# First run's output and query moved ahead of the second group's power products; gate rows in the first carries; eleven weight slots and ten row slots

### What is the reference?

```python
z = rmsnorm(h, g_mix) @ w_in
conv_val, conv_gate, rwkv_in, gate_logits = split(z)
y_a = conformer_conv(conv_val, conv_gate, ...)          # 31 taps, layer norm, silu, @ w_conv_out
y_b = rwkv7_mix(rwkv_in, ...)                           # recurrence over the tokens, 8 heads of 64
gate_a, gate_b = split(sigmoid(gate_logits))
h = h + (gate_a * y_a + gate_b * y_b) @ w_o             # "output"
# peer_ffn, for x = rmsnorm(h, g_ffn)
q = (x @ w_q).reshape(tokens, 8, 2, 128)                # "query"
s = einsum('thcd,hcnd->thcn', q, sub_keys)              # "scores"
best_s, e = top 16 of the 16 x 16 sums of the two top 16 lists, per head   # "selection", 128 experts a token
act = gelu(einsum('td,ted->te', x, expert_u[e]))        # "dots"
h = h + einsum('te,ted->td', softmax(best_s) * act, expert_v[e])           # "values"
return rmsnorm(h, g_final)
```

### What does the change do?

The second group's power products are written behind and between the first run's output, query and scores, which follow its state steps; the eight state steps of the first group stand before most of the products. The first half of the gate rows is computed in the first carries. The sigmoid of the gates is one instruction for both halves. Queries are turned, copied and waited for by half. The list of weight slots has eleven slots instead of ten, the reloads for the second run are seven instead of eight, and the gathered rows have ten slots instead of twelve. Banks and scratch places are assigned anew. In the first group, the order of stack and power products is changed.

```diff
-        own_slots.append(ring_flat[:, TW:TW + PAIR * TW])
+        own_slots += [ring_flat[:, TW:TW + PAIR * TW], carve(scratch0, PAIR * TW)]
-        SLOTS = 12
-        row_ring = carve(scratch0, SLOTS, D)
+        SLOTS = 10
+        row_ring = carve(scratch0 + PAIR * TW, SLOTS, D)
-        first_slots = (0, 1, 0, 1) + (2, 3, 4, 5, 6, 0, 1, 7) + (9, 8) + (2, 3, 4, 5, 6, 0, 1, 7, 9, 8, 2, 3, 4, 5)
-        again = [BRANCH2, BRANCH2 + 1, O["out"], O["out"] + 1] + [O["query"] + n for n in range(4)]
-        own_loads = list(zip(once + in_pass[0] + again, first_slots + (1, 7, 9, 8, 1, 7, 9, 8)))
+        first_slots = (0, 1, 0, 1) + (2, 3, 4, 5, 6, 9, 0, 1) + (7, 8) + (2, 3, 4, 5, 6, 9, 0, 1, 7, 8, 2, 3, 4, 5)
+        again = [BRANCH2, BRANCH2 + 1, O["out"], O["out"] + 1] + [O["query"] + n for n in range(3)]
+        own_loads = list(zip(once + in_pass[0] + again, first_slots + (10, 0, 1, 7, 10, 0, 1)))
+                elif s == 9:
+                    sp.wait_ge(tiles_used, N_TILES)
                 else:
-                    sp.wait_ge(conv_summed, 4)
+                    sp.wait_ge(app_ready[0], 8)
```

TensorE, from the first carries on:

```diff
             pe.wait_ge(tm_ready, 8)
+            own_gates(0, KD)
             pe.wait_ge(y_split, 2)
+            pe.wait_ge(gate_sig, 1)
             carry_values(0, 0)
             carry_values(0, 1).then_inc(carry_sum, 1)
             pe.wait_ge(f_ready, 4)
+            pe.wait_ge(g_ready, 2)
+            recur(0)
             grams(1, 1, "lt")
+            recur(1)
             grams(1, 1, "l")
-            pe.wait_ge(g_ready, 2)
-            grams(1, 0, "lt")
-            grams(1, 0, "l")
-            value_product(1, 1)
-            first_power(1, 1)
-            first_turned(1, 1)
+            recur(2)
             pe.wait_ge(conv_summed, 5)
             conv_sum(0)
-            recur(0)
+            recur(3)
+            grams(1, 0, "lt")
+            recur(4)
+            own_gates(KD, KD + 4)
+            recur(5)
+            own_gates(KD + 4, 2 * KD)
+            grams(1, 0, "l")
+            recur(6)
+            conv_sum(1)
+            value_product(1, 1)
+            recur(7)
+            first_power(1, 1)
+            state_out(0)
+            first_turned(1, 1)
+            group_mean(0)
             value_product(1, 0)
-            recur(1)
-            own_gates(0)
-            recur(2)
             first_power(1, 0)
+            group_spread(0)
+            conv_branch()
             first_turned(1, 0)
-            recur(3)
+            mix_branch(0)
             apply_power(1, 1, 0)
-            second_products(1, 1)
-            conv_sum(1)
-            recur(4)
+            second_product(1, 1, False)
+            turn_merged(0)
+            second_product(1, 1, True)
+            out_layer(0, range(KD))
             apply_power(1, 0, 0)
+            turn_out(0)
+            second_product(1, 0, False)
+            token_sums(0)
+            query_half(0, 0)
+            query_half(0, 1, range(4))
+            turn_query(0, 0)
+            query_half(0, 1, range(4, KD))
+            second_product(1, 0, True)
+            turn_query(0, 1)
             apply_power(1, 1, 1)
-            recur(5)
-            second_products(1, 0)
-            own_gates(1)
-            recur(6)
+            scores(0)
             third_product(1, 1)
             apply_power(1, 0, 1)
-            recur(7)
+            third_product(1, 0)
             apply_power(1, 1, 2)
-            third_product(1, 0)
-            state_out(0)
             apply_power(1, 0, 2)
-            group_mean(0)
             apply_power(1, 1, 3)
             apply_power(1, 0, 3)
-            group_spread(0)
-            conv_branch()
             carry_keys(0)
             carry_keys(1).then_inc(carry_sum, 1)
-            mix_branch(0)
+            repeat_half(0, 0)
             carry_values(1, 0)
             carry_values(1, 1).then_inc(carry_sum, 1)
-            turn_merged(0)
             recur(8)
...
```

VectorE, from the first group's norm on:

```diff
             gather_out(0)
-            add_power(1, 0, 2)
             group_diff(0)
-            add_power(1, 1, 3)
             group_gain(0)
-            add_power(1, 0, 3)
-            split_y(1, 1)
             group_variance(0)
-            split_y(1, 0)
+            group_root_finish(0)
             gate_conv()
+            group_finish(0)
+            add_power(1, 1, 0)
+            merge(0)
+            copy_merged(0)
+            add_power(1, 0, 0)
+            add_residual(0)
+            token_mean(0)
+            token_root(0)
+            copy_query(0, 0)
+            add_power(1, 1, 1)
+            copy_query(0, 1)
+            add_power(1, 0, 1)
+            select_halves(0)
+            add_power(1, 1, 2)
+            add_power(1, 0, 2)
+            select_pairs(0)
+            add_power(1, 1, 3)
+            add_power(1, 0, 3)
+            split_y(1, 1)
+            split_y(1, 0)
             carries_keys(1)
-            merge(0)
+            soften(0)
             carries_values(1)
...
             merge(1)
             copy_merged(1)
-            expert_dots(0, 0, 2)
+            expert_dots(0, 1, 3)
             add_residual(1)
...
```

More of the change, by code:

```diff
@@ L513, in bass_transformer_pair @@
         rows_copied = sem("rows_copied")
-        out_rows_at, query_rows_at = (lambda p: 3 * p + 2), (lambda p: 3 * p + 4)
+        out_rows_at, query_rows_at = (lambda p: 3 * p + 2), (lambda p, n: 3 * p + 3 + n)
         rows_turned = sem("rows_turned")
-        merged_turn, out_turn, query_turn = (lambda p, n=n: 1 + 3 * p + n for n in (1, 2, 3))
+        merged_turn, out_turn, query_turn = (lambda p: 4 * p + 2), (lambda p: 4 * p + 3), (lambda p, n: 4 * p + 4 + n)
         own_used = sem("own_used")
@@ L1343, in _, with own_gates @@
             mm.then_inc(bonus_sum, 1)
-            def own_gates(half):
-                for g in range(half * KD, (half + 1) * KD):
+            def own_gates(first, last):
+                for g in range(first, last):
                     own_rows("gates", g, MISC_BANK, x_tok[:, g % KD].rearrange("p i t -> p (i t)"))
@@ L1408, in first_turned, with second_product @@
                 product(tg, hh, "l2t", G_L, lambda h: gram[hh][0:nt, G_LT, h, 0:nt]).then_inc(pow_sum[hh], 1)
+            def second_product(tg, hh, turned):
+                nt = group(tg)[1]
+                if turned:
+                    product(tg, hh, "l4t", G_L2, lambda h: gram[hh][0:nt, G_L2T, h, 0:nt]).then_inc(pow_sum[hh], 1)
+                else:
+                    pe.wait_ge(pow_ready[hh], 7 * tg + 4)
+                    product(tg, hh, "l4", G_L2T, lambda h: gram[hh][0:nt, G_L2, h, 0:nt]).then_inc(pow_sum[hh], 1)
             def second_products(tg, hh):
[L1411 to L1414, removed]
+                second_product(tg, hh, False)
+                second_product(tg, hh, True)
             def third_product(tg, hh):
@@ L1545, in conv_branch @@
             def conv_branch():
-                pe.wait_ge(gate_sig, 2)
                 pe.wait_ge(cv_act, CV_OUT)
                 for k in range(4):
-                    own_rows("branch", k, BRANCH_BANKS[0], branch[:, k, :], last=3)
+                    own_rows("branch", k, BRANCH_BANK, branch[:, k, :], last=3)
             def mix_branch(p):
@@ L1553, in mix_branch @@
                 for k in range(4, KD):
-                    own_rows("branch", k, BRANCH_BANKS[1], branch[:, k, :], first=4, p=p)
+                    own_rows("branch", k, BRANCH_BANK, branch[:, k, :], first=4, p=p)
             chunk = lambda v, k: v[:, k % 2, k // 2 * TO:(k // 2 + 1) * TO]
@@ L1571, in _, with query_half @@
             X5_AT = (2 * CH, 0)
-            def query_half(p, n):
+            def query_half(p, n, chunks=range(KD)):
                 half = HALF_ORDER[p][n]
                 pe.wait_ge(hx_ready, 2 * (p + 1))
-                for k in range(KD):
-                    own_rows("query", half * KD + k, QUERY_BANKS[half], x5[:, k, X5_AT[half]:X5_AT[half] + TO], p=p)
+                if n > 0:
+                    pe.wait_ge(own_mean, 2 * p + 1)
+                for k in chunks:
+                    own_rows("query", half * KD + k, QUERY_BANKS[n], x5[:, k, X5_AT[half]:X5_AT[half] + TO], p=p)
             def token_sums(p):
@@ L1599, in scores, with repeat_half @@
                 mm.then_inc(tail_sum, 1)
-            def repeat_rows(p):
-                for k in range(KD):
+            def repeat_half(p, n):
+                for k in range(4 * n, 4 * n + 4):
                     for j in range(QUADS):
-                        mm = pe.matmul(psum[j * TO:(j + 1) * TO, REP_BANKS.start + k // 4, k % 4 * P:(k % 4 + 1) * P], x5[:, k, CH:CH + TO], const("ident"),
+                        mm = pe.matmul(psum[j * TO:(j + 1) * TO, REP_BANKS[n], k % 4 * P:(k % 4 + 1) * P], x5[:, k, CH:CH + TO], const("ident"),
                                        start=True, stop=True)
-                mm.then_inc(tail_sum, 1)
+                if n > 0:
+                    mm.then_inc(tail_sum, 1)
```

(141 more changed lines are left out.)

110 lines of the change are left out of this document (48 added, 62 removed).

### What did one profiled run look like?

One profiled execution on the slowest core, in us unless ns is written; L12 is line 12 of the kernel. 1 busy time (PEld: TensorE's weight loads), 2 busy tenths in 40 slices (PEclk: granted clock), 3 DMA queues, 4 the chain that ended last, 5 costly groups with the idle time before them and its releaser, 6 DMA issues.

```text
span 723.5 us, 14597 instructions; the slowest of 8 cores (699.5 to 723.5 us)
## 1 busy us (share of the span) xinstructions
PE 583.3 (81%) x5463; PEld 497.2 (69%) x5463; DVE 425.4 (59%) x784; ACT 288.1 (40%) x534; POOL 116.3 (16%) x92
## 2 busy tenths in 40 slices
PE   7999999997999999999679988789787516625125
PEld 6998897876899999999677988777654403412011
DVE  4679577578767777767696734742521613480640
ACT  5465646464555555555565633223401010120000
POOL 0000000003010000000011430620200062245761
PEclk9999999998999999999898989989979856965556
DMA  7886334613677765656412496317987089539995
GB/s 204 230 289 218 112 117 117 204 58 118 178 234 256 236 218 183 195 178 196 123 59 67 136 288 210 120 57 234 300 300 269 9 248 354 205 117 320 329 332 203
DMA packets 35235, 141.51 MB, mean 196 GB/s; under 512 B 3936, under 2 KB 5472, under 8 KB 30560
## 3 DMA queue, kind: packets, MB, share of 16 engines
q1 hardware_dynamic: 25952, 107.04, 46.5%
q0 software_dynamic: 9216, 33.56, 14.0%
HBM read 140.45 MB, written 0.13 MB: 194 GB/s over the span
## 4 chain that ended last, share of the span: by engine, by line
PE 60%; DVE 13%; issue 11%; DMA 5%; ACT 3%; POOL 3%; another core or an unknown queue 3%; DVEq 0%; POOLq 0%; ACTq 0%; SPq 0%
PE psum L896 16%; PE psum L954 8%; PE psum L938 7%; PE psum L1252 6%; PE psum L1394 5%; PE psum L1200 3%; POOL big L867 2%; DMA big<-expert_v,big 2%; PE psum L1299 2%; DVE w_lo L642 2%; PE psum L1461 1%; DMA big<-expert_u,big 1%; PE psum L1385 1%; DMA ring<-w_ffn 1%
## 5 line engine op out<-in xcount | busy, mean ns | idle before, releaser
L642 DVE TENSOR_TENSOR w_lo<-ring,w_hi 128x1024 fp32r<-128x1024 f32 x105 | 128.3, 1222 | 50.4 <-ACT w_hi L628 50.1
L628 ACT ACTIVATE w_hi<-ring 128x1024 fp32r<-128x1024 f32 x107 | 112.0, 1052 | 52.8 <-DVE big L2115 25.8
L896 PE MATMUL psum<-x_hi,w_hi 128*128 128x256 f32 (+1 forms) x368 | 105.5, 287 | 6.6 <-DVE x_lo L1859 4.2
L896 PE MATMUL psum<-x_lo,w_hi 128*128 128x256 f32 (+1 forms) x368 | 105.1, 286 | 0.0
L896 PE MATMUL psum<-x_hi,w_lo 128*128 128x256 f32 (+1 forms) x368 | 105.1, 285 | 0.0
L896 PEld LDWEIGHTS psum<-x_hi,w_hi 128*128 128x128 f32 x368 | 70.8, 192 | 9.1 <-issue 8.3
L1616 PE MATMUL psum<-big 128*32 128x256 f32 x256 | 29.6, 587 | 56.0 <-DMA big<-expert_v,big 36.0
L896 PEld LDWEIGHTS psum<-x_lo,w_hi 128*128 128x128 f32 x368 | 70.5, 192 | 0.7
L896 PEld LDWEIGHTS psum<-x_hi,w_lo 128*128 128x128 f32 x368 | 70.8, 192 | 0.0
L1616 PEld LDWEIGHTS psum<-big 128*32 128x32 f32 x256 | 12.0, 153 | 72.7 <-issue 72.1
L954 PE MATMUL psum<-x_hi,w_hi 128*128 128x256 f32 x192 | 57.5, 300 | 2.9 <-DVE w_lo L642 2.6
(11 more groups left out here) (386 smaller groups left out, 1128.5 us busy)
## 6 DMA issues: line engine op xcount, KB each, us to landing
ring<-w_ffn SPq DMA_DIRECT2D x66, 512.0 KB, 4.1
big<-w_own SPq DMA_DIRECT2D x18, 1024.0 KB, 7.8
ring<-w_in SPq DMA_DIRECT2D x33, 512.0 KB, 4.0
own_late<-w_own SPq DMA_DIRECT2D x14, 1024.0 KB, 10.2
big<-w_cmp SPq DMA_DIRECT2D x8, 512.0 KB, 6.5
ring<-w_out SPq DMA_DIRECT2D x8, 512.0 KB, 3.5
ring<-w_own SPq DMA_DIRECT2D x4, 1024.0 KB
big<-w_rg SPq DMA_DIRECT2D x8, 320.0 KB, 5.5
```

The costliest lines, as they stand in the source:

```text
L628: act.activation(w_hi[:, n % RING, :], ring[:, n % RING, :], ACT.Copy).then_inc(high_ready, 1)
L642: eng.tensor_tensor(w_lo[:, n % RING, :], ring[:, n % RING, :], w_hi[:, n % RING, :].bitcast(F32), ALU.subtract).then_inc(low_ready2 if n ...
L896: mm = pe.matmul(dst, w[:, slot, k * P:(k + 1) * P], x[:, k, t0:t0 + width], start=(n == 0), stop=(n == 3 * len(chunks) - 1))
```

### How long did it take before?

| what | value |
|---|---|
| time, median of 3 runs | 720.59 us (720.44 to 722.29) |
| profiled execution: its time | 725.25 us |
| profiled execution: span of the slowest core | 723.5 us |
| spans of the 8 cores | 699.5 to 723.5 us |
| mean granted TensorE clock of the slowest core | 0.886 |
| busy: TensorE / VectorE / ScalarE / GpSimd | 583.3 / 425.4 / 288.1 / 116.3 us |
| moved by DMA | 141.51 MB, 196 GB/s in the mean |

### What happened to the run time?

Run time went up by 0.69%.

The changed kernel is slower: 725.95 us in the median of 20 runs, beside 722.09 us for the kernel before in 20 runs of the same chips. The ratio is 1.0069, with a 95% interval of 1.0045 to 1.0094: small, but clear of noise. Each ratio in this document is formed from the runs in which neither die lagged behind at a lower clock (14 of the changed kernel's 20), so it is not the quotient of the two medians. The profiled execution has a span of 722.7 us on its slowest core (core 4), beside 723.5 us before.

The account below looks back on a forecast made before the run. The prediction took a chain, not one engine, as the bound: state steps, outputs, queries, products and carries, then gathers. Picks 10 us earlier, less about 2 us for gathers, gave 8 to 10 us off 720.6: 711 us, between 699 and 724.

Parts of the forecast that it names:

- The stations: Eighth state step near 498 us, first run's selection at 550, sixteenth step near 579, second merge about 589, second picks near 629.
- ten us off the second run's picks: Second run: merge at about 589 us instead of 599.0, then 40 us to the picks, known near 629, 10 us earlier.
- the 15.9 us wait: Second run's merge waited until 599.0 us for TensorE's branch rows, whose second weights landed late; first run's selection also in the way.
- The term that was too small: Behind the second picks: two row slots fewer leave two more gathers of 0.5 MB, about 2 us.
- The way to the other side: First run's output awaits query weights, its selection delays second-group additions: sixteenth step 595, picks 645, total 727 us; slower 0.17.

### Why the prediction of 711 us was wrong

The forecast was faster, 711 us between 699 and 724. The kernel took 725.95 us beside 722.09, ratio 1.0069.

**Main cause.** The new order of work brings nothing, and the new slot counts cost. With the order kept and the old counts restored (twelve row slots, ten weight slots), the ratio to the kernel before is 1.002 (0.9998 to 1.0041), so not distinguishable from it; with the new counts it is 1.0069 (1.0045 to 1.0094). In the median of the eight cores, the eight state steps of the first group end 18.1 us earlier (491.4 instead of 509.5 us), but the output, query, selection and products that used to lie between and behind the second group's steps now stand in front of them. The sixteenth step ends 17.8 us later (576.1 instead of 558.3). From there the second merge is 14.6 us nearer than it was (12.2 instead of 26.8), because the selection is already made. These sums are nearly equal: the second merge comes 3.2 us later. TensorE was busy for 89.7 of the 120 us between 470 and 590 us before and for 89.0 after (core 2): the work moved along one chain, and its gaps are as long as they were.

**What held.** The stations were forecast well, measured by the median core. The first picks were put at 550 us and came at 549.6; the sixteenth step at 579 and came at 576.1; the merge at 589 and came at 588.3; the second picks at 629 and came at 625.9. Some of this is luck: the eighth step was put at 498 and came at 491.4, so the way from it to the first picks took 58.2 us where 52 were forecast, and the two errors cancelled.

**The step that failed: ten us off the second run's picks.** The prediction took the distance from these stations, built from undisturbed durations, to the slowest core of one profile of before (merge at 599.0, picks at 639.3), and took it off the median time of 720.6 us. Three things were wrong with it.

- The profiled execution took 725.25 us, 4.7 more than the median that the gain was taken off, and its slowest core had a wait that four cores did not have. In the median of the eight cores the merge was already at 585.1 and the picks at 628.7 before the change. Against these the same forecast says no gain: merge 4 us later, picks equal. The spans of before lay between 699.5 and 723.5 us, which was the warning.
- The wait did not go away. The merge was to follow the last state step by 10 us. It did so on cores 0 to 3 (10.0 to 10.9 us), but took 12.1 to 17.7 on cores 4 to 7, and 15.8 on the slowest. So even from slowest core to slowest core the picks gained 5.2 us (639.3 to 634.1) and not 10.
- The stretch behind the picks grew by 4.2 us in the median core (82.0 to 86.2) and not by 2.

**The cause given for the 15.9 us wait was wrong.** The prediction said that the second branch weights landed late, and that the new slot would cure it. With the gathers held back until the second merge, and the weights' loads left as they are, the wait fell to 3.8 to 4.0 us on all eight cores, which is TensorE's own time for these rows. So it needs the gathers, and in these profiles, one of each kernel, it was longer the more row slots the gathers could fill at once. The semaphore that TensorE raises behind these rows tells by how much they are late: on undisturbed cores it rises within 0.1 us of the last record's end, on the slowest core before at 598.9 us, 12.2 us after it. On the four late cores of a profile this delay was 3.5 to 4.1 us with eight row slots in the kernel before, 4.9 to 8.2 with ten and 5.8 to 12.6 with twelve; in the changed kernel, with ten, it was 2.1 to 7.6, and with twelve put back 4.4 to 10.3. With five gathers sent ahead of the state steps and six between the sixteenth step and the merge, it was under 0.4 us on all cores.

What exactly is late isn't seen in a record: TensorE's matmuls have all begun long before, and whether the gathers act by their traffic or by their issue on GpSimd was not separated. The fetch of instructions was one candidate. The Trainium skill, "Advanced Engine Details and Errata", section "ISA Cache", gives an engine 32 KB for instructions (128 KB on TensorE), in lines of 256 instructions. The Trainium skill, "DMA: Bandwidth & Descriptors", section "Queues, rings and completion order", has each DMA engine serve its queues in turn, a packet at a time. The profile of before lists instruction packets too, 44 of 16 KB and 23 of 8 KB on its slowest core. But the traces do not bear out that their fetch is the delay: on each core of each profile, the last instruction packet ahead of the merge had landed before the first of the rows' matmuls began (on the slowest core before, at 582.3 us against 583.4).

**The term that was too small.** Two row slots fewer were priced at 2 us. With 46 gathers left instead of 44, the stretch from the second picks to the end grew by 4.2 us. Not all of it is the slots': with twelve restored in the changed kernel it was 84.9 us, 2.8 more than before with the same 44 gathers left. The kernel before with ten row slots alone showed 4.4 us more in that stretch and 1.003 (1.0005 to 1.0055) in the time. With eight it showed 6.9 us more, but only 1.0017 (1.0 to 1.0034) in the time, as the picks came 4.1 us earlier. So the stretch grows with the slots taken away, and the time follows only in part.

**What the new weight slot did.** It shortened the way from the second merge to the second picks from 42.3 to 37.4 us, and it delayed the sixteenth step from 571.5 to 576.1, both beside the same order with ten weight slots. The fewer row slots are not the cause of either: the gathers begin only behind the sixteenth step, and in the kernel before ten row slots left the way from merge to picks as it was (40.6 us, 40.4 with twelve). The slot's first load waits for the second group's additions and holds three more back in the same queue, and these four land among the state steps. The gain and the loss are of one size.

**The way to the other side** that was named, a selection that delays the additions, is there in part. TensorE waits 3.0 and 5.1 us for additions around it. But with the selection put back behind the state steps the kernel was slower, 729.39 us, ratio 1.0149 (1.0105 to 1.0193). It isn't what cost the gain.

**Left open.** The 0.5% between the changed kernel and the same order with the old slots was not divided between row slots and weight slot by runs of their own. The granted clock may have a part in it. Between 470 and 590 us it was 0.86 to 0.90 on the eight cores before and 0.83 to 0.86 in the same order with the old slots. In the changed kernel it was 0.82 to 0.84 on six cores and 0.71 on cores 0 and 1. In 8 of the 14 runs behind its ratio two neighbouring cores had a mean clock of 0.85 to 0.87 over the span, and in none of the ten runs with the old slots. Those 8 runs are 0.6 us longer in the median than the other 6, so this accounts for little. An earlier start of the gathers did not help: with the first five gathers 26 us earlier the ratio was 1.0065 (1.0041 to 1.0089). But as they delayed the sixteenth step by 4.6 us, what it would bring without that was not measured.

### What carries over to other kernels?

A forecast of a station is to be compared with the same station on the same kind of core: where cores differ by 24 us, read it on all eight, and don't book the slowest core's accident as a gain of the change. Take the profile's own time as the base of such a difference, and not the median of other executions. When work is moved ahead on a chain, add up the chain to the next common station before and after: here the engine's idle time in it stayed as it was, and so did the sum. A buffer that only holds prefetched rows is worth what it lets in before the consumer starts, and its traffic is paid for by whoever runs beside it. Here two row slots fewer cost 0.3% and four fewer 0.2%.

### What was not expected of the hardware?

With the gathers running, one rather simple step, 32 matmul records of 3.6 us and then a VectorE product, took 4.0 us on four cores of a die and 9.7 to 16.6 us on the other four. With ten row slots instead of twelve it was 4.0 and 8.9 to 12.1 us, with eight 3.9 to 4.0 and 7.5 to 8.0 us. With the gathers held back it took 3.8 to 4.0 us on all. On the late cores TensorE's semaphore rises 2.1 to 12.6 us after the modelled end of its last record, so that such a record's end does not tell when the work was done.

Which die is late changed from profile to profile: cores 4 to 7 before, after, with eight row slots and with the selection put back; cores 0 to 3 with ten row slots and with the new order on the old slots. The last two ran on one chip, and the kernels with eight row slots and with the selection put back on another, so it may go by the chip and not by the kernel; that was not tested.

Transfers that meet the second carries and state steps go with a later end of these: the sixteenth step ended at 571.5 us with the four loads of 1 MB issued well before, at 576.1 with the loads beside the steps, at 580.7 with five gathers added. The steps themselves read nothing of what these transfers bring. By which way they are delayed was not shown.
